# One hybrid decoder trunk on eight cores: projections moved under the load of x, and a new order of the filling work inside the attention stage

## What was changed

Layer 0 starts its projections chunk by chunk while x is still being loaded. The loads of x and of the weight tiles are chained in an alternating order, and k and v of the second pair of heads are projected there as well, for all chunks. The norm of chunk c+1 is put into TensorE's order behind the first two of the five projections of chunk c. In the attention of both layers the filling work is laid out by a step at which each piece is due, against an estimate of the room in each step; copies out of a filling bank are issued one step later than before, and the gate and the pooling in more and later steps. At the two kinds of border (into layer 1's projections, into the MLP) the last chunk's norm is started after one matmul group, and the matmuls that read that chunk are given to TensorE in pieces of two rows.

```diff
+FIRST = (0, 4, 12, 24)
+LAST = (3, 11, 23, 39)
+NSTEP = 160
+LEAD = [[k + (c,) for c in range(NCH) for k in (("q", 0), ("k", 0), ("v", 0)) + more] for more in ((("k", 1), ("v", 1)), ())]
+POS = 2
+RATIO = 1.43
+
+def m1_schedule(l):
+
+    steps = m1_steps()
+    tasks = []
+    for m in range(4):
+        for c in range(NCH):
+            gate = 13 if c >= 2 else 1
+            for kind in "qkv":
+                if (kind, m, c) in LEAD[l]:
+                    continue
+                free = 40 * (m - 1) + (LAST[c] if kind == "q" else 0) if m else -1
+                if kind != "q" and m:
+                    free = 40 * (m - 1) + 1
+                due = 40 * m + FIRST[c] - (gate if kind != "v" else 1)
+                if kind == "k" and c < 2:
+                    due = 40 * m - 2
+                tasks.append([due, max(free, 0), (kind, m, c)])
+            if c >= 2:
+                tasks.append([40 * m + FIRST[c] - 11, max(0, 40 * (m - 1) + LAST[c] if m else 0), ("gA", m, c)])
+    for i, g in enumerate((3, 2, 1, 0)):
+        for c in range(NCH):
+            if ("u", g, c) not in LEAD[l]:
+                tasks.append([200 + 4 * i + c, 0, ("u", g, c)])
+    cost = lambda t: 0.4 if t[0] == "gA" else 1.8
+    total = sum(cost(t[2]) for t in tasks)
+    act = [0.2 + 0.83 * sum(x[2] for x in s[5]) / 1024.0 for s in steps]
+    pe = [0.67 * sum(x[2] for x in s[5]) / 1024.0 for s in steps]
+    room = [max(0.05, RATIO * a - p) for a, p in zip(act, pe)]
+    k = total / sum(room)
+    plan = {}
+    spent, target = 0.0, 0.0
+    cur = None
+    for s in range(-1, NSTEP):
+        out = []
+        if s >= 0:
+            target += room[s] * k
+        while True:
+            if cur is None:
+                avail = sorted(t for t in tasks if t[1] <= s)
+                must = bool(avail) and avail[0][0] <= s + 1
+                if not avail or s < 0 or not (must or spent + 0.22 <= target):
+                    break
+                t = avail[0]
+                tasks.remove(t)
+                cur = [t, 0]
+            must = cur[0][0] <= s + 1
+            if not (must or spent + 0.22 <= target):
+                break
+            task = cur[0][2]
+            out.append((task, cur[1]))
+            cur[1] += 1
+            spent += 0.4 if task[0] == "gA" else 0.45
+            if task[0] == "gA" or cur[1] == 4:
+                cur = None
+        target = max(target, spent - 0.6) if s < 0 else target
+        plan[s] = out
+    if tasks or cur:
+        raise ValueError("left over: %r" % (tasks,))
+    return plan
...
     for l in range(L_DEPTH):
-        seen = [("q", 0), ("k", 0), ("v", 0)]
-        for w in m1_plan():
-            for t in w[0] + w[1] + w[2]:
+        seen = list(dict.fromkeys(t[:2] for t in LEAD[l]))
+        plan = m1_schedule(l)
+        for s in range(-1, NSTEP):
+            for t, k in plan[s]:
                 if t[0] in "qkvu" and t[:2] not in seen:
                     seen.append(t[:2])
         out += [(l,) + s for s in seen]
...
                 src, nk = source(order[nl[0]])
-                S.dma("pool", sl_ring[i], ring[i][:, 0:nk, :], src, writes=[R_ring[i]])
+                S.dma("pool", sl_ring[i], ring[i][:, 0:nk, :], src,
+                      reads=R_x[0][5:6] if nl[0] == 0 else (), writes=[R_ring[i]])
                 nl[0] += 1
...
-        for c in range(NCH):
+        def load_x(c):
             for j in range(4):
                 S.dma("sp", S.slot("x%d_%d" % (c, j)), xs[:, c, 2 * j:2 * j + 2, :], x_d[c, :, 2 * j:2 * j + 2, :],
-                      writes=[R_x[c][2 * j], R_x[c][2 * j + 1]])
+                      reads=[R_ring[2 * c]] if c else (), writes=[R_x[c][2 * j], R_x[c][2 * j + 1]])
+
+        load_x(0)
         S.op("dve", lambda e: e.memset(btok[:, :, :, :], 0.0), writes=R_btok)
         S.op("dve", lambda e: e.memset(ksb[:, :, :, :], 0.0), writes=R_ksb)
+        S.op("dve", lambda e: e.memset(ksum[:, :, :], 0.0), writes=R_ksum)
+        pump(3)
+        S.dma("pool", sl_oh, kz[64:72, :, :, :], oh_d, writes=flat(R_k))
+        S.dma("pool", S.slot("wpl"), wpl[:, :, :, :], w_pool_d, writes=[R_wpl])
+        for c in range(1, NCH):
+            load_x(c)
+            pump(3 + 2 * c)
         pump()
...
-            S.op("pe", fn, reads=R_sq[i] + [R_cb], writes=[PB[b]])
+            S.op("pe", fn, reads=res + [R_cb], writes=[PB[b]])
...
             S.op("pe", fn, reads=[R_rstd[i], R_pv], writes=[PB[b]])
...
+        def norm_apply(c, b, gcol, dst=None):
+            norm_spread(c, b)
             for kc in range(8):
-                if dst is None:
-                    out, res = hs[:, c, kc, :], R_h[c][kc]
-                else:
-                    out, res = dst[0][:, kc, :], dst[1][kc // 2]
-                S.op("dve", lambda e: e.scalar_tensor_tensor(
-                    out, xs[:, c, kc, :], pv[:, gcol + kc:gcol + kc + 1], bank(b), ALU.mult, ALU.mult),
-                    reads=[R_x[c][kc], PB[b], R_pv], writes=[res])
+                norm_scale(c, kc, bank(b), [PB[b]], gcol, dst)
+
+        def first_squares(c):
+            for j in range(4):
+                S.op("act", lambda e: e.activation(sqa[:, 2 * j:2 * j + 2, :], xs[:, c, 2 * j:2 * j + 2, :], AF.Square),
+                     reads=R_x[c][2 * j:2 * j + 2], writes=R_sqa[2 * j:2 * j + 2])
...
             def long_bank():
                 fctr[0] += 1
-                return 6 + fctr[0] % 2
+                b = 6 + fctr[0] % 2
+                run_due("ev%d" % b)
+                return b
 
             def short_bank():
-                return 6 + (fctr[0] + 1) % 2
+                b = 6 + (fctr[0] + 1) % 2
+                run_due("ev%d" % b)
+                return b
+
+            def settle():
+                for tag in ("ev6", "ev7", "bs"):
+                    run_due(tag)
...
-            S.dma("pool", sl_oh, kz[64:72, :, :, :], oh_d, writes=flat(R_k))
-
-            nb = [0]
-            for c in range(NCH):
-                for kind in ("q", "k", "v"):
-                    b = nb[0] % 6
-                    nb[0] += 1
-                    if kind == "v":
-                        proj_v(l, 0, c, b)
-                    else:
-                        w, rw = W(l, kind, 0)
-                        mm8(b, w, rw, c)
-                        if kind == "q":
-                            evac_q(c, b, ("act", "act"))
-                        else:
-                            evac_k(c, b, 0, ("dve", "dve"))
-                    if c == 3 and kind != "v":
-                        rel(l, kind, 0)
-                if c < len(tail):
-                    tail[c]()
-
+            if l:
+                S.dma("pool", sl_oh, kz[64:72, :, :, :], oh_d, writes=flat(R_k))
...
-                    later(2, "um", True, um)
...
+            def block_sums(st):
+                for h in range(2):
+                    S.op("dve", lambda e: e.tensor_copy(ksb[0:64, st, h, :], ksum[h * 64:(h + 1) * 64, st, :]),
+                         reads=[R_ksum[st]], writes=[R_ksb[st]])
...
-                if c == 2:
-                    for h in range(2):
-                        S.op("dve", lambda e: e.tensor_copy(ksb[0:64, st, h, :], ksum[h * 64:(h + 1) * 64, st, :]),
-                             reads=[R_ksum[st]], writes=[R_ksb[st]])
...
-                    later(2, "gB%d" % c, True, lambda: gate_b(m, c))
...
-                    return [(0.4, lambda: gate_a(t[1], t[2]))]
+                    def wait():
+                        settle()
+                        later(2, "gA%d" % t[2], True, lambda: gate_a(t[1], t[2]))
+                    return [(0.4, wait)]
...
-                        u_done(m, c, b, now[0] >= 120)
+                        settle()
+                        run_due("ud")
+                        if c == 3:
+                            rel(l, "u", m)
+                        late_u = now[0] >= 120
+                        later(1, "ev%d" % b, False, lambda: u_done(m, c, b, late_u))
                         return
                     if c == 3:
                         rel(l, kind, m)
                     if kind == "q":
-                        evac_q(c, b, ("dve", "act"))
+                        later(1, "ev%d" % b, False, lambda: evac_q(c, b, QE))
                     else:
-                        evac_k(c, b, m % 2, ("dve", "act"))
+                        later(1, "ev%d" % b, False, lambda: evac_k(c, b, m % 2, QE))
+                        if c >= 2:
+                            later(2, "bs", False, lambda: block_sums(m % 2))
...
+            def lead(k, task):
+                kind, m, c = task
+                b = k % 6
+                if kind == "v":
+                    proj_v(l, m, c, b)
+                    return
+                w, rw = W(l, kind, m)
+                for i in range(0, 8, 2):
+                    mm8_part(b, w, rw, c, i, i + 2)
+                if kind == "q":
+                    evac_q(c, b, ("act", "act"))
+                elif kind == "k":
```

(152 more changed lines are left out.)

## The computation

```python
for layer in range(2):
    h = rms_norm(x, norm_mix_g[layer])
    q, k, v, u, gates = split(h @ w_in[layer])        # 512, 512, 512, 512, 2048 columns
    y_a = moba_attention(q, k, v) @ w_branch_a[layer] # own block of 256 keys, causal, and the 3 best
                                                      # earlier blocks, ranked by q . mean(k of the block)
    y_b = multiscale_pool(u, w_pool[layer], pool_scale[layer]) @ w_branch_b[layer]
    g = sigmoid(gates)
    x = x + (g[0] * y_a + g[1] * y_b) @ w_out[layer]
    h = rms_norm(x, norm_ffn_g[layer])
    a = h @ w_up[layer]
    c = conv_b + sum(conv_w[j] * shift(a, 2 - j) for j in range(3))   # along the sequence, causal
    gate, val = split(c)
    x = x + (silu(gate) * val) @ w_down[layer]
return rms_norm(x, norm_final_g)
```

## Baseline

| | before |
|---|---|
| time, median of 3 runs (lowest to highest) | 2075.25 us (2074.87 to 2077.33) |
| profiled execution: its own time | 2076.59 us |
| its span, slowest core (all cores) | 2075.5 us (2067.5 to 2075.5) |
| TensorE matmul busy | 1879.0 us, 91% |
| VectorE busy | 1260.3 us, 61% |
| ScalarE busy | 826.2 us, 40% |
| TensorE's share of the chain that ended last | 81% |

### Profiler output for the unedited kernel

One profiled execution on the slowest core, in us unless ns is written; L12 is line 12 of the kernel. 1 busy time (PEld: TensorE's weight loads), 2 busy tenths in 40 slices (PEclk: granted clock), 3 DMA queues, 4 the chain that ended last, 5 costly groups with the idle time before them and its releaser, 6 DMA issues.

```text
span 2075.5 us, 32261 instructions; the slowest of 8 cores (2067.5 to 2075.5 us)
## 1 busy us (share of the span) xinstructions
PE 1879.0 (91%) x12086; PEld 948.3 (46%) x12288; DVE 1260.3 (61%) x1720; ACT 826.2 (40%) x995; POOL 124.9 (6%) x240
## 2 busy tenths in 40 slices
PE   1878877999999999999988887799999999999997
PEld 1645544444444444444455554444444444444443
DVE  2744555333578748768774554633346884894887
ACT  3466556222334314224436555532223440440442
POOL 1000000000010000000010000000000000000000
PEclk9999999999999999999999999999999999999998
DMA  9100110222132222222140010013222232222214
GB/s 227 19 13 4 27 16 12 31 42 36 16 57 36 41 41 33 39 42 32 20 59 12 7 27 8 14 21 46 31 31 42 41 41 36 35 38 41 39 19 163
DMA packets 38664, 79.62 MB, mean 38 GB/s; under 512 B 4320, under 2 KB 8544, under 8 KB 38496
## 3 DMA queue, kind: packets, MB, share of 16 engines
q0 software_dynamic: 33760, 60.39, 19.9%
q1 hardware_dynamic: 4752, 17.15, 2.5%
HBM read 129.51 MB, written 8.39 MB: 66 GB/s over the span
## 4 chain that ended last, share of the span: by engine, by line
PE 81%; DVE 6%; issue 5%; ACT 4%; DMA 2%; SPq 1%; DVEq 0%; POOL 0%; ACTq 0%; POOLq 0%
PE ps L463 41%; PE ps L976 14%; PE ps L468 5%; PE ps L919 5%; PE ps L757 4%; ACT Pt L774 3%; PE ps L791 3%; PE ps L863 3%; PE ps L860 3%; PE ps L502 2%; DMA xs<-xt 2%; DVE hs L458 1%; SPq L152 1%; PE ps L448 1%; PE ps L432 1%
## 5 line engine op out<-in xcount | busy, mean ns | idle before, releaser
L463 PE MATMUL ps<-hs,ring 128*128 128x512 bf16 x3880 | 873.0, 382 | 16.7 <-DVE hs L458 9.4
L463 PEld LDWEIGHTS ps<-hs,ring 128*128 128x128 bf16 x3968 | 389.6, 98 | 485.4 <-issue 26.2
L774 ACT ACTIVATE Pt<-ps 128x1024 bf16<-128x1024 f32 x320 | 277.4, 894 | 82.2 <-PE ps L757 51.4
L976 PE MATMUL ps<-hid,ring 128*128 128x512 bf16 x1378 | 304.9, 379 | 1.6
L955 DVE SCALAR_TENSOR_TENSOR tg<-ps,pv,tg 128x1024 f32<-128x1024 f32 (+2 forms) x176 | 225.7, 1282 | 75.9 <-ACT tg L951 66.7
L951 ACT ACTIVATE tg<-ps,pv 128x1024 f32<-128x1024 f32 x88 | 106.1, 1205 | 333.7 <-PE ps L463 333.7
L955 DVE SCALAR_TENSOR_TENSOR tv<-ps,pv,tv 128x1024 f32<-128x1024 f32 (+2 forms) x176 | 225.2, 1280 | 13.2 <-ACT tv L951 4.0
L976 PEld LDWEIGHTS ps<-hid,ring 128*128 128x128 bf16 x1408 | 137.1, 98 | 163.6 <-issue 0.6
L468 PE MATMUL ps<-hs,ring 128*128 128x512 bf16 x580 | 172.4, 392 | 20.7 <-DVE ub L592 7.9
L757 PE MATMUL ps<-qz,kz 72*128 72x512 bf16 (+3 forms) x640 | 184.0, 358 | 0.0
L951 ACT ACTIVATE tv<-ps,pv 128x1024 f32<-128x1024 f32 x88 | 106.0, 1204 | 194.9 <-PE ps L463 194.9
(11 more groups left out here) (81 smaller groups left out, 1414.3 us busy)
## 6 DMA issues: line engine op xcount, KB each, us to landing
ring<-w_up POOLq DMA_DIRECT2D x88, 256.0 KB, 3.9
ring<-w_in POOLq DMA_DIRECT2D x64, 256.0 KB, 4.7
xs<-xt SPq DMA_DIRECT2D x16, 512.0 KB, 27.5
yt<-yst SPq DMA_DIRECT2D x16, 512.0 KB, 2.6
ring<-w_down POOLq DMA_DIRECT2D x32, 224.0 KB, 3.6
ring<-w_ab POOLq DMA_DIRECT2D x16, 256.0 KB, 4.9
ring<-w_out POOLq DMA_DIRECT2D x16, 256.0 KB, 4.6
ring<-w_down POOLq DMA_DIRECT2D x16, 256.0 KB, 3.9
```

Source lines behind the costliest of these rows:

```text
L463: S.op("pe", lambda e: [e.matmul(bank(b), w[:, kc, :], hs[:, c, kc, :], start=(kc == 0), stop=(kc == 7)) for kc in range(8)][-1], reads=[r ...
L774: S.op("act", lambda e: e.activation(Pt[:, pi, 0:n], ps[:, sl * 1024:sl * 1024 + n], AF.Exp, scale=0.125), reads=[PB[2 * sl], PB[2 * sl + ...
L976: S.op("pe", lambda e: [e.matmul(bank(b), w[:, kc, :], hid[:, kc, c * 512:(c + 1) * 512], start=(kc == 0), stop=(kc == nk - 1)) for kc in ...
```

## Timing with the edit

The edit saved 3.6% of the run time.

The changed kernel takes 2000.5 us (median of 4 runs, 2000.1 to 2001.4) against 2075.3 us: a ratio of 0.9638, 95% interval 0.9622 to 0.9655. The profiled execution has a span of 1999.1 us, 76.4 us less than the 2075.5 us of before.

The account below looks back on a forecast made before the run. TensorE was taken to bound the kernel nearly everywhere, the change acting where it idles. Savings of 12 (start) + 11 (projections) + 56 (attention) + 4 (borders) = 83 us, shaded to 79, gave 1996 us, range 1962 to 2036.

Parts of the forecast that it names:

- the start: Before layer 0's attention: eight projections behind the last chunk's norm, attention beginning near 70 us instead of 82, 12 us less.
- the projections taken out of layer 0: Layer 0's attention: the second head pair's eight projections, 14.4 us, leave the filling work; 11 us counted, some having covered a wait.
- attention: Both layers' attention: half of TensorE's 56 us idle time goes, 28 us in either layer, 56 us together.
- the borders: At the borders, a matmul group waits for up to eight scalings, 5.35 us, where the first row suffices; about 4 us in all.
- the standing ahead: Layer 1's attention: copies out of filling banks precede exponentials in ScalarE's order, partly causing 32 waits, half of 56 us idle.
- the uneven spread: Layer 1's attention: unevenly spread filling work, with those copies, read as causing the values' 32 waits, half of 56 us idle.
- the last chunk's arrival: At the start: the last chunk of x waits for seven weight tiles instead of ten, arriving at 47 to 52 us.
- The rival: Start and attention: x some 10 us later, some 100 filling tasks each stalled 0.4 us; near 2090 us; slower 0.04.

## Review

### Why the prediction was right in its sum, and wrong in its start

The forecast was 1996 us (1962 to 2036), from a sum of 83 us shaded to 79; the spans differ by 76.4 us and the medians by 74.8 us. That the sum came so close is partly luck, since errors cancelled: against the forecast the start came out 28.5 us worse and the projections taken out of layer 0 2.7 us worse, attention 21.9 us better and the borders 2.7 us better.

**The main cause is in the attention stages.** They became 86.2 us shorter (46.5 us in layer 0, of which 8.3 us is work moved to the start, and 39.7 us in layer 1). The forecast said that the values waited for exponentials because copies out of the filling banks (the two banks of results through which the filling work goes) stood ahead of them in ScalarE's order. Right: that wait fell from 28.0 to 3.7 us in layer 1, and the stage from 277.9 to 238.2 us. Layer 1's gain divides like this. With ScalarE's half of a copy put before VectorE's in the kernel before, and nothing else, the stage took 261.6 us (16.3 us less). With everything of the change but the late copies it took 253.1 us (8.5 us less again, for the layout of the filling work and the later gate together). With the copies a step later it took 238.2 us (14.9 us less). The shares hang on the order in which the parts are added: everything of the change but the order of the halves took 262.6 us, 15.3 us less than before, so the halves added last are worth 24.4 us and not 16.3 us. By that the order of the halves is the largest single cause, and the parts together give more than each alone. Late copies without the new order of the halves and without the new layout were not run.

**The step that was too coarse: why the copies were slow.** The forecast gave the standing ahead and the uneven spread as the reasons and did not read ScalarE's own waits. These have 23.3 us (14.9 + 8.4) of waits that ended with VectorE's half of the same bank, with exponentials behind them (34.4 us in the changed kernel with the old order of halves). A bank is copied out in two halves into one buffer, the second half after the first, and before the change ScalarE came second. Late issue and order of the halves are two different cures of one queue. The uneven spread, on the other hand, was over-rated: with the filling work laid out by the three windows again and the rest of the change kept, layer 1's attention took 238.0 to 243.5 us, against 237.5 to 238.4 us.

**The size in attention.** The forecast let half of 56 us of idle time go in each layer. In layer 1 the idle time fell by 28.9 us, as forecast (24.3 us of it is the wait for exponentials), but TensorE's busy time fell too, from 221.9 to 211.1 us, which the forecast had taken as fixed. So the term was 39.7 us where 28 us stood. In layer 0 it was 38.2 us (276.5 to 238.3 us, measured with the start put back as it was before), again where 28 us stood. The mean granted clock rose from 0.95 to 0.97, but that is not all of it: core 2 before and core 3 after both had 0.97 in that stage and were busy for 220.4 and 214.0 us. There the lengths of the single matmuls add up to 601.6 and 599.1 us, so most of the 6.4 us is that they overlap more in the record; that they do so because fewer waits part them was not shown.

**The step that failed: the start.** Twelve us less were forecast, from the assumption that TensorE keeps up with the load, so that only eight of twenty projections lie behind the last chunk. The start became 16.5 us longer. Chunk 1 of x was complete at 41 us instead of 32 us, behind ten weight tiles that all had been requested by 19.4 us, and eighteen projections still lay behind it, three of which could have run in the 12.6 us that TensorE waited. With weight tiles 4, 6 and 8 held back until chunks 1, 2 and 3 of x had landed, attention began at 87.6 to 92.3 us instead of 96.3 to 98.5 us. The rest is the chunk's cycle of 17.0 us, for which the forecast had no term. In it the steps of the norm follow one another: squares 3.9 us, their sum 0.9 us, 2.7 us in which the root stands behind copies of projected banks in ScalarE's order, root and reciprocal 0.9 us, spreading 2.0 us, its copy 0.6 us, scaling 5.4 us; the next squares wait for the scaling. The five projections, about 1.9 us each at full clock, did not fill it: TensorE waits 3.7 us for each reciprocal. So the last chunk's arrival, which the forecast put at 47 to 52 us, set nothing: it was there by about 57 us, and its squares began at 71.0 us.

**Projections out of layer 0.** Eleven us were forecast and 8.3 us came: 238.3 us of attention with all the filling work, 230.0 us without the eight projections. That does not pay for the start. With the start put back as it was before and all else changed, the span was 1990.0 us, 9.1 us shorter than the changed kernel's.

**Borders.** Four us were forecast and 6.7 us came (5.1 + 1.6 us outside start and attention). TensorE's wait for scaled rows fell from 5.6 to 1.8 us between the two attention stages and from 3.9 to 1.8 us behind the second; the rest of the difference was not traced.

**The rival** was later x, and late copies that hold the two filling banks, near 2090 us. The first half came true for chunk 1, 9 us later, and with the cycle it cost 16.5 us; the second did not: TensorE idles for 27.2 us in layer 1's attention, its filling projections wait there for no copy of q or k, and for the copies of the pooling only 4.9 us in ten waits.

### What to carry to other kernels

Where two engines share a copy into one tracked buffer and one of them also feeds the critical engine, let that engine go first, and look at the waits of the feeding engine itself, not only at those of the engine it feeds. A copy that nothing needs soon is better issued behind the next critical instruction than at once. Work moved under a load only pays if the load really arrives in the order in which the work needs it: look for requests that nothing holds back, and count the cycle of one piece, not only its matmuls; and what can run without the next piece should not stand behind it in the engine's order.

### What the runs showed of the hardware

TensorE's granted clock fell in the new start. TensorE had projected up to 29.7 us and then waited 12.6 us for chunk 1. From 30 to 50 us the windows show this (length; busy time of PE, PEld, DVE, ACT and POOL; granted clock, DMA share, GB/s):

```profile
30.00:35.00 5.00, 0.00 (x0) 0.00 (x0) 0.00 (x0) 1.33 (x2) 0.00 (x0) 0.85 1.06 231
35.00:40.00 5.00, 0.00 (x0) 0.00 (x0) 0.00 (x0) 1.84 (x2) 0.00 (x0) 0.50 1.06 240
...
45.00:50.00 5.00, 4.31 (x32) 4.28 (x33) 2.01 (x5) 0.60 (x1) 0.00 (x0) 0.50 1.01 301
```

At 0.50, the 1.2 GHz level, the 32 matmuls of a v projection took 3.42 us; at 1.00, the 2.4 GHz level, 1.95 us. It was so again behind the next two norms (3.44 and 3.47 us), 4.5 us in all. In the kernel before, TensorE idled for 4 to 11 us between the norms, with only norm matmuls ahead, and the clock read 1.00 throughout the start.

The Trainium skill's page "PSUM — Partial Sum Buffer", in its summary of rules for kernel authors, says to evacuate promptly, since its 2 MiB are tight. In this kernel, with two banks for the filling work, the measurement says the opposite for the copies that share ScalarE with the exponentials: 253.1 us at once, 238.2 us a step later.
